# Forgetting attention: the values of a pair's two heads rounded in two halves, each at a step of its own

### Which function is being tuned?

```python
def fox_prompt(q, k, v, logf):
    ...
    F = jnp.cumsum(logf, axis=1)
    ...
    def block(args):
        qi, Fi, i = args
        s = jnp.einsum('bqhd,bkhd->bhqk', qi, k).astype(jnp.float32) * SCALE
        s = s + Fi[..., None] - Fk[:, :, None, :]
        qpos = i * FOX_QBLK + jnp.arange(FOX_QBLK)
        s = jnp.where(kpos[None, :] <= qpos[:, None], s, -jnp.inf)
        p = jax.nn.softmax(s, axis=-1)
        return jnp.einsum('bhqk,bkhd->bqhd', p.astype(v.dtype), v)
    ...
```

### What does the change do?

ScalarE's one copy of a pair's values becomes two, one for each head, and so does VectorE's subtraction. Head 0's half for the next pair is made in step 10 (ScalarE) and step 11 (VectorE) of the pair before, once that pair's four groups of head 0 are done; the first pair of a layer makes its own in step 1. Head 1's half is made in step 3 (ScalarE) and step 4 (VectorE). `fv_hi` and `fv_lo` count halves, and TensorE waits for one ahead of group 0 and of group 4.

```diff
--- before.py
+++ after.py
@@ -950,6 +950,10 @@
                     copy(hh[:, bass.ds(t + 4, 1), c0:c0 + 512].rearrange("p t n -> p (t n)"),
                          qf[:, bass.ds(t, 1), c0:c0 + 512].rearrange("p t n -> p (t n)")).then_inc(sm("fo_hi"), 1)
 
+                def value_hi(t, h):
+
+                    copy(fvh[:, :, 128 * h:128 * h + 64], vf[:, 0:TT, bass.ds(t * P + 64 * h, 64)]).then_inc(sm("fv_hi"), 1)
+
                 def fox_pair(t, first, last):
                     pr = snap(act, l * 4 + t)
 
@@ -976,11 +980,17 @@
                             m_row(2 * t + 2 + e // 8, 3, 0)
                         if e in (0, 2):
                             stack_hi(t, 1, 1 - e // 2)
-                        if e == 1:
-                            act.wait_ge(sm("pv_mm"), pr * 8)
-                            vdst = fvh[:, :, :].rearrange("p t (a n) -> p t a n", n=64)[:, :, 0:3:2, :]
-                            vsrc = vf[:, 0:TT, bass.ds(t * P, P)].rearrange("p t (a n) -> p t a n", n=64)
-                            copy(vdst, vsrc).then_inc(sm("fv_hi"), 1)
+                        if e == 1 and first:
+                            if l:
+                                act.wait_ge(sm("pv_mm"), l * 32)
+                            value_hi(t, 0)
+                        if e == 3:
+                            if l or not first:
+                                act.wait_ge(sm("pv_mm"), pr * 8)
+                            value_hi(t, 1)
+                        if e == 10 and not last:
+                            act.wait_ge(sm("pv_mm"), pr * 8 + 4)
+                            value_hi(t + 1, 0)
                         if e == 3 and not first:
                             o_hi(t - 1, 1)
                         if e == 9 and not last:
@@ -1509,6 +1519,12 @@
                                           ps[:, 4 + g % 2, 0:(k1_ - k0) * P].rearrange("p (k n) -> p k n", n=P),
                                           pth[jb][:, k0:k1_, (i % 2) * P:(i % 2 + 1) * P].bitcast(F32), ALU.subtract).then_inc(sm("ft_lo"), 1)
 
+                def value_lo(t, h):
+
+                    dve.wait_ge(sm("fv_hi"), (l * 4 + t) * 2 + h + 1)
+                    dve.tensor_tensor(fvl[:, :, 128 * h:128 * h + 64], vf[:, 0:TT, bass.ds(t * P + 64 * h, 64)],
+                                      fvh[:, :, 128 * h:128 * h + 64].bitcast(F32), ALU.subtract).then_inc(sm("fv_lo"), 1)
+
                 def fox_pair(t, first, last):
                     for e in range(16):
                         if e >= 1:
@@ -1530,11 +1546,12 @@
                         if e == 3 and last:
                             dve.wait_ge(sm("ada_ev"), NADA * (l + 1))
                             coefs([1, 2, 3])
-                        if e == 1:
-                            dve.wait_ge(sm("fv_hi"), l * 4 + t + 1)
-                            half = lambda t_: t_[:, :, :].rearrange("p t (a n) -> p t a n", n=64)[:, :, 0:3:2, :]
-                            dve.tensor_tensor(half(fvl), vf[:, 0:TT, bass.ds(t * P, P)].rearrange("p t (a n) -> p t a n", n=64),
-                                              half(fvh).bitcast(F32), ALU.subtract).then_inc(sm("fv_lo"), 1)
+                        if e == 1 and first:
+                            value_lo(t, 0)
+                        if e == 4:
+                            value_lo(t, 1)
+                        if e == 11 and not last:
+                            value_lo(t + 1, 0)
                         if e == 2 and not first:
                             o_norm(t - 1, 1)
                         if e in (9, 12) and not last:
@@ -1991,8 +2008,8 @@
                         pe.matmul(ps[:, bank, :], zerob[:, :], cb[:, :], start=True, stop=False, skip_group_check=True)
                     if part == 0:
                         pe.wait_ge(sm("ft_lo"), pr * NFT + BT[2 * jj + 1] + NBT[2 * jj + 1])
-                    if jj == 0 and part == 0:
-                        pe.wait_ge(sm("fv_lo"), pr + 1)
+                    if jj in (0, 4) and part == 0:
+                        pe.wait_ge(sm("fv_lo"), pr * 2 + h + 1)
                     vsl = slice(64 * h, 64 * h + P)
                     for kb in range(part * (J + 1), (part + 1) * (J + 1)):
                         q0 = P if kb == 2 * J + 1 else 0
```

### Where does the old version spend its time?

One profiled execution on the slowest core, in us unless ns is written; L12 is line 12 of the kernel. 1 busy time (PEld: TensorE's weight loads), 2 busy tenths in 40 slices (PEclk: granted clock), 3 DMA queues, 4 the chain that ended last, 5 costly groups with the idle time before them and its releaser, 6 DMA issues. The chain is left out here.

```text
span 2928.1 us, 47656 instructions
## 1 busy us (share of the span) xinstructions
PE 2769.6 (95%) x19305; PEld 2634.5 (90%) x19305; DVE 1329.0 (45%) x2421; ACT 983.8 (34%) x1994; POOL 133.8 (5%) x107
## 2 busy tenths in 40 slices
PE   6999888899999999999999997889999999999997
PEld 5999767798999999999989996777989999999997
DVE  3236766616433333333461477665183333333335
ACT  4215755625222112211242266555251122111222
POOL 0000011102000000000010001111100000000000
PEclk8999999999999999999999999999999999999999
DMA  8200032132111111111323002221221111111121
GB/s 303 73 33 32 30 117 77 58 132 89 58 58 43 57 58 57 57 58 58 114 70 102 19 16 88 88 75 59 108 74 53 51 50 43 43 43 43 43 88 60
DMA packets 139500, 203.25 MB, mean 69 GB/s; under 512 B 8416, under 2 KB 94480, under 8 KB 138832
## 3 DMA queue, kind: packets, MB, share of 16 engines
q1 hardware_dynamic: 139360, 201.27, 20.1%
HBM read 170.45 MB, written 31.00 MB: 69 GB/s over the span
## 5 line engine op out<-in xcount | busy, mean ns | idle before, releaser
L1685 PE MATMUL ps<-hh,wh 128*128 128x352 f32 x2112 | 692.8, 328 | 15.1 <-DVE wl L1173 11.0
L1687 PE MATMUL ps<-hh,wl 128*128 128x352 f32 x2112 | 681.8, 323 | 0.0
L1686 PE MATMUL ps<-hl,wh 128*128 128x352 f32 x2112 | 680.2, 322 | 0.0
L1685 PE MATMUL ps<-uh,wh 128*128 128x352 f32 x1536 | 500.2, 326 | 4.1 <-DVE modn L1637 2.6
L1687 PE MATMUL ps<-uh,wl 128*128 128x352 f32 x1536 | 493.1, 321 | 0.0
L1686 PE MATMUL ps<-ul,wh 128*128 128x352 f32 x1536 | 493.1, 321 | 0.0
L1685 PEld LDWEIGHTS ps<-hh,wh 128*128 128x128 f32 x2112 | 398.5, 189 | 21.3 <-DVE wl L1173 11.0
L1686 PEld LDWEIGHTS ps<-hl,wh 128*128 128x128 f32 x2112 | 399.9, 189 | 1.3
L1687 PEld LDWEIGHTS ps<-hh,wl 128*128 128x128 f32 x2112 | 398.7, 189 | 0.0
L645 ACT ACTIVATE wh<-raw 128x2048 fp32r<-128x2048 f32 (+1 forms) x86 | 164.4, 1911 | 580.1 <-PE ps L2106 579.2
L1650 DVE TENSOR_TENSOR y<-ps,y 128x352 f32<-128x352 f32 x336 | 172.9, 522 | 351.9 <-PE ps L1687 351.6
(11 more groups left out here) (288 smaller groups left out, 4012.5 us busy)
## 6 DMA issues: line engine op xcount, KB each, us to landing
ada_v<-w_ada SPq DMA_DIRECT2D x32, 1024.0 KB, 6.3
raw<-w_up SPq DMA_DIRECT2D x32, 1024.0 KB, 5.3
raw<-w_down SPq DMA_DIRECT2D x32, 1024.0 KB, 5.0
raw<-w_in SPq DMA_DIRECT2D x12, 1024.0 KB, 7.0
x_kept<-xr SPq DMA_DIRECT2D x6, 1408.0 KB, 9.4
xf<-x_kept SPq DMA_DIRECT2D x2, 4224.0 KB, 13.2
x_kept<-xf SPq DMA_DIRECT2D x6, 1408.0 KB, 5.7
xr<-x_kept SPq DMA_DIRECT2D x2, 4224.0 KB, 13.6
```

What stands on the lines that cost most here:

```text
L1685: pe.matmul(out, w_hi, m_hi, start=start and k == 0, stop=False)
L1686: pe.matmul(out, w_hi, m_lo, start=False, stop=False)
L1687: return pe.matmul(out, w_lo, m_hi, start=False, stop=stop and k == nk - 1)
```

### How long did it take before?

| | before |
|---|---|
| time, median of 3 runs | 2929.44 us (2928.64 to 2931.75) |
| profiled execution, its own time | 2929.84 us |
| its span | 2928.1 us |
| mean granted TensorE clock | 0.983 |
| TensorE (PE) busy | 2769.6 us, 95% |
| VectorE (DVE) busy | 1329.0 us, 45% |
| ScalarE (ACT) busy | 983.8 us, 34% |
| GpSimd (POOL) busy | 133.8 us, 5% |

### Faster or slower?

Faster: a run takes 1.1% less time than it did.

The changed kernel takes 2897.70 us (median of four runs, 2896.44 to 2900.39) against 2929.36 us for the kernel before, measured beside it: 31.7 us or 1.06% faster, ratio 0.9894 with a 95% interval of 0.9881 to 0.9907.

What follows compares the result with a forecast made beforehand. VectorE's order was taken to set TensorE's pace at each pair's start. Gains of 22 us (six later pairs) and 2 us (first pairs), less 3 us for new halves, made 21 us: 2908 us, between 2898 and 2919 us.

Steps and rivals of the forecast that it cites:

- the copy on VectorE sets TensorE's pace at each pair's start: Forgetting attention, pair starts: VectorE waits 2.46 us for `fvh`, works 1.22 us; TensorE's transposes wait 3.21 us for `ptl`.
- six pairs get 2.7 us back: Starts of the six later pairs: first `ptl` at about 442.9 instead of 445.59 us, saving some 2.7 of 3.21 us.
- the first pairs 1 us: Each layer's first pair still makes one half in step 1, about 1 us sooner: 2 us for two layers.
- the clock would stay at full speed behind the short wait: Behind TensorE's wait at the six later pairs' starts: what is left should be too short for the clock to fall.
- of 2.5 us a pair only 1 us counts: Half-clock stretch behind the wait: worth 2.5 us at full clock, counted as 1 us because VectorE and ScalarE were full.
- the new half in steps 3 and 4: Steps 3 and 4, where engines are full: the half may hold TensorE some 0.4 us, 3 us in eight pairs.
- The 24 us forecast for the pair starts: Pair starts: 22 us gained in the six later pairs and 2 us in the first pairs of two layers.
- the sum of 21 us: Whole kernel: 22 us for six later pairs, plus 2 for first pairs, minus 3 for the new halves.
- The strongest way to a slower kernel: Behind pair starts: saved wait returns a step later, new halves add about 10 us, 2939 us; chance of slower 0.02.

### Why the prediction had the mechanism right and left part of the gain out

The main cause: VectorE no longer works on the values ahead of the first rest of the probabilities (`ptl`) at a pair's start. It used to wait there 2.46 us for ScalarE's copy and work 1.22 us on its own, while TensorE waited 3.2 us for the rest of the probabilities and then worked at half clock. A pair runs in 16 steps, and TensorE transposes a block's probabilities in each. By the timelines of both kernels, from a pair's transposes of step 0 to those of step 3, the starts of the six later pairs became shorter by 22.1 us in all, 15.8 us of it waiting and 6.3 us the half clock behind it; those of the two first pairs became shorter by 2.0 us. A second profile of the changed kernel gives the same 22.1 and 2.0 us. Together they are 24.1 of the 33.4 us by which the profiled spans differ (the median times differ by 31.7 us).

- *That the copy on VectorE sets TensorE's pace at each pair's start, and that six pairs get 2.7 us back and the first pairs 1 us.* Right in mechanism and size. TensorE's wait at the second pair went from 3.21 to 0.53 us, and at a first pair from 3.2 to 2.2 us; six times 2.7 and two times 0.95 make 18.1 us, and the recorded waits fell by 18.0 us, from 37.8 to 19.8. That the place counts and not the split alone was shown by making head 0's half in step 1 again: the wait came back to 2.24 us, and only 11.2 of 28.8 us were left.
- *That the clock would stay at full speed behind the short wait.* Right: 1.00 in the stretch after, against 0.50 before.
- *That of 2.5 us a pair only 1 us counts, since VectorE and ScalarE were full in that stretch.* The sum was right, 6.3 us against the forecast 6 for six pairs, but by luck: the 1 us was a guess, and no pair shows it. In the first layer, where the number was read, the clock was worth 1.4 us a pair: from the transposes of step 2 to those of step 3 it is 5.05 us before and 3.63 us after. In the second layer it was worth 0.6 to 0.7 us, because the half-clock stretch ended sooner there: 4.24 us before and 3.63 us after in its second pair, these lines of the kernel before, then of the kernel after.

```profile
1883.50 0.93 PE L1966 MATMUL ps<-ident,pbuf 128*128 128x128 f32 x5 [3.19 <-DVE ptl10a L1508]
1887.74 1.10 PE L1966 MATMUL ps<-ident,pbuf 128*128 128x128 f32 x6
```

```profile
1860.31 0.93 PE L1983 MATMUL ps<-ident,pbuf 128*128 128x128 f32 x5 [0.51 <-DVE ptl10a L1518]
1863.94 0.88 PE L1983 MATMUL ps<-ident,pbuf 128*128 128x128 f32 x6 [0.50 <-DVE ptl11a L1518]
```

  The reason given was half right. VectorE's order needs 3.63 us in both kernels (in the first layer's second pair, from its first `ptl` of step 1 to the first of step 2, 445.59 to 449.22 us before and 439.46 to 443.10 us after), so TensorE cannot be quicker than that; but in the kernel before VectorE then sat 1.47 us waiting for TensorE. A busy share of 1.97 of 2 us told that VectorE was working in that window, and not that it would work to the end of the stretch. With the wait kept and filled with zero matmuls, the same stretches of the six later pairs became shorter by the same 6.3 us. The 14.0 us by which TensorE's busy time fell are no price of the clock: part of them comes back as new waits for VectorE, and part lies outside the FoX stages.
- *That the new half in steps 3 and 4 may hold TensorE by some 0.4 us a pair, 3 us in eight pairs.* This was the mis-sized term. With the twelve later halves left out, the time from a later pair's start to the next was the same to within 0.1 us (47.27 to 47.35 us without them, 47.23 to 47.37 us with them), and TensorE's waits for VectorE were the same.
- *What the sum left out.* Two stretches in which the kernel before ran at half clock and the kernel after did not. One is inside the FoX stages, in the middle of the second layer's second pair, and gave 1.8 us; with small losses elsewhere the stages, 25.4 us shorter in all, gained 1.3 us beyond the pair starts. The other is right behind each FoX stage, 1.55 us for each layer. TensorE is fully busy in both kernels there; the kernel before, and then the kernel after at the matching place behind the first stage (busy us of PE, PEld, DVE, ACT, POOL, then the granted clock):

```profile
588.00:596.00 8.00, 8.00 (x48) 6.05 (x47) 3.18 (x9) 3.59 (x15) 0.00 (x0) 0.80 0.70 231
```

```profile
572.00:580.00 8.00, 8.00 (x55) 5.86 (x56) 4.43 (x10) 4.49 (x20) 0.00 (x0) 1.00 0.78 262
```

  Why the clock fell in these places stays open: TensorE's wait ahead of them is the same in both kernels (1.61 us behind the first stage). With the wait at the pair starts filled with zeros, the clock still fell behind the second stage, though not behind the first.
- *What is left.* Of the 33.4 us, 25.4 lie in the FoX stages and 3.1 right behind them; the other 4.9 us lie where the two kernels are the same. Of this the second profile of the changed kernel, with a span of 2898.9 in place of 2894.7 us, has only 0.7 us, while its FoX stages gain the same 25.4 us. It is a difference between executions, and its source was not found.
- *The forecast itself.* 2908 us, with a range of 2898 to 2919 us, had the direction right; 2897.7 us lies 0.3 us under the range's lower edge. The 24 us forecast for the pair starts are the 24.1 us measured. What the sum of 21 us was short of are the 3 us taken off for the new halves, the 4.4 us from the clock in places that it did not look at, and a few microseconds outside the FoX stages.

The strongest way to a slower kernel, that the saved wait comes back a step later, did not happen: TensorE's wait ahead of the next transposes is 0.49 us.

### What carries over to other kernels?

Where an engine's program order puts a copy that is not yet needed ahead of a result that another engine waits for, move the copy to a step with slack. Splitting it by its first reader can free a place in an earlier step even with a single buffer. A TensorE wait has two prices, its own length and the half-clock stretch behind it. The second is read by comparing the time from one piece of TensorE's work to the next with the time that the other engines' order needs for the same span, not by their busy share in a window; and it is read at more than one place, since here it was 1.4 us in one layer and 0.7 us in the other. A gain should be summed over the stage that was changed and not over the whole kernel: the stages' 25.4 us came out the same in two executions whose spans differ by 4.2 us.

### What did the runs show of the hardware?

At a pair's start, a wait of 2.24 us on TensorE came with half clock (0.50 at 446 to 448 us, in the kernel that was split only), and so did one of 3.21 us; waits of about 0.5 us did not. The length of the wait alone does not decide it. In the middle of the second layer's second pair TensorE waits 1.40 us in the kernel before and 1.42 us in the kernel after, ahead of the same work. Then the first runs at half clock, and the second at full clock (each transposes' row, then a window behind it; before, then after):

```profile
1907.71 0.93 PE L1966 MATMUL ps<-ident,pbuf 128*128 128x128 f32 x5 [1.40 <-DVE ptl10a L1508]
1910.00:1912.00 2.00, 2.00 (x10) 1.48 (x10) 0.00 (x0) 0.00 (x0) 0.00 (x0) 0.50 0.00 0
```

```profile
1883.67 0.93 PE L1983 MATMUL ps<-ident,pbuf 128*128 128x128 f32 x5 [1.42 <-DVE ptl10a L1518]
1886.00:1888.00 2.00, 2.00 (x18) 1.72 (x17) 1.37 (x3) 1.14 (x5) 0.00 (x0) 1.00 0.00 0
```

A `fvl` half takes VectorE 0.68 us, but 1.78 us in step 4 of the second and third pair of each layer, where GpSimd's `hl` has started 0.05 us earlier; where `fvl` comes first, it is `hl` that takes 1.80 in place of 1.28 us. The timeline of the kernel after:

```profile
446.59 1.28 POOL L583 TENSOR_TENSOR hl<-qf,hh 128x512 fp32r<-128x512 f32 x1 [9.52 <-ACT hh L645]
446.64 1.78 DVE L1525 TENSOR_TENSOR fvl<-vf,fvh 128x512 fp32r<-128x512 f32 x1
...
541.10 0.68 DVE L1525 TENSOR_TENSOR fvl<-vf,fvh 128x512 fp32r<-128x512 f32 x1
541.13 1.80 POOL L583 TENSOR_TENSOR hl<-qf,hh 128x512 fp32r<-128x512 f32 x1 [9.57 <-ACT hh L645]
```

The one that starts second takes longer by about what the first still needed (1.10 us longer where 1.23 us were left, and 0.52 us where 0.65 us were left). The Trainium skill, "SBUF — State Buffer", section "SBUF: two separate sides", has VectorE and GpSimd share a pair of ports that the first to start holds for its whole instruction, among others for VectorE operations with two SBUF inputs (here `vf` and `fvh`) against a GpSimd operation that reads SBUF (here `qf` and `hh`); these rows agree with it.
